# Dealing an expert's rows over the slots of an indirect transfer

## The edit

Before, slot s holds the row of rank s, so an expert with 36 rows fills slots 0 to 35. Now `slot_id` at places 0, 5, 10, ... holds 0 to 15, at 1, 6, 11, ... 16 to 31, and so on: the 80 slots are filled in steps of five. Nothing else knows of the order. One index instruction on GpSimd becomes five.

```diff
 CAP = 80
+DEAL = 5 if CAP % 5 == 0 else 4
...
-            step(pool.iota(iot[:, 0:CAP], [[1, CAP]], base=0, channel_multiplier=0))
+            for turn_ in range(DEAL):
+                step(pool.iota(iot[:, turn_:CAP:DEAL], [[1, CAP // DEAL]], base=turn_ * (CAP // DEAL),
+                               channel_multiplier=0))
```

## What the kernel has to compute

```python
g_idx = jnp.argmax(g_logits, axis=-1)                      # one of 4 groups
...
top_v, top_i = lax.top_k(e_logits, TOP_K_INNER)            # two of its 8 experts
gates = jax.nn.softmax(top_v, axis=-1) * g_prob[:, None]
...
for e in range(N_EXPERTS):                                 # 32
    hid = jax.nn.silu(t @ p["w_gate"][e]) * (t @ p["w_up"][e])      # 1024 -> 256
    out = out + (hid @ p["w_down"][e]) * combine[:, e:e + 1]        # 256 -> 1024
```

## The kernel as it stood

| | |
|---|---|
| time, median of 3 runs | 891.29 us (889.91 to 895.24) |
| the profiled execution | 895.63 us, its span 893.9 us |
| TensorE matmul busy | 826.7 us, 92% of the span |
| GpSimd busy | 145.3 us, 16% |
| DMA | 167.60 MB, mean 188 GB/s over the span |
| of it, the software queue (indirect transfers) | 6144 packets, 9.45 MB |
| reload of one weight part | 1024.0 KB, about 20 us from issue to landing |
| gather of one expert | 8.1 us from issue to landing |
| scatter of one expert | 7.3 us from issue to landing |

### Profiler output for the unedited kernel

One profiled execution on the slowest core, in us unless ns is written; L12 is line 12 of the kernel. 1 busy time (PEld: TensorE's weight loads), 2 busy tenths in 40 slices (PEclk: granted clock), 3 DMA queues, 4 the chain that ended last, 5 costly groups with the idle time before them and its releaser, 6 DMA issues. The chain is left out here.

```text
span 893.9 us, 21582 instructions
## 1 busy us (share of the span) xinstructions
PE 826.7 (92%) x9261; PEld 678.5 (76%) x9261; DVE 339.3 (38%) x761; ACT 220.0 (25%) x497; POOL 145.3 (16%) x173
## 2 busy tenths in 40 slices
PE   5999999999999999999999997799999999888935
PEld 4778777877878888778888885677888887677722
DVE  2897986435630132402223447311121121111116
ACT  4402225434221100212211212122222222221203
POOL 1294100014400000000000000122223323222100
PEclk9999999999999999999999988699999999999978
DMA  9741272122123900511111426599999999999335
GB/s 254 222 123 33 40 206 93 49 69 72 63 95 134 361 11 1 189 50 46 48 48 71 165 71 245 205 357 363 384 386 380 380 395 365 371 363 331 122 109 232
DMA packets 76534, 167.60 MB, mean 188 GB/s; under 512 B 25712, under 2 KB 56560, under 8 KB 63616
## 3 DMA queue, kind: packets, MB, share of 16 engines
q1 hardware_dynamic: 61060, 151.45, 47.7%
q0 software_dynamic: 6144, 9.45, 3.2%
q10 hardware_dynamic: 9276, 5.93, 2.1%
HBM read 158.09 MB, written 17.88 MB: 197 GB/s over the span
## 5 line engine op out<-in xcount | busy, mean ns | idle before, releaser
L941 PE MATMUL bank<-act_a,weight_ring 128*128 128x288 f32 x768 | 191.3, 410 | 1.2 <-ACT act_a L1486 1.2
L941 PEld LDWEIGHTS bank<-act_a,weight_ring 128*128 128x128 f32 x768 | 146.5, 192 | 41.7 <-ACT act_a L1486 1.7
L1229 PE MATMUL bank<-weight_ring,act_b 128*128 128x256 f32 x512 | 114.2, 385 | 0.0
L1229 PEld LDWEIGHTS bank<-weight_ring,act_b 128*128 128x128 f32 x512 | 98.4, 193 | 13.6
L1838 DVE TENSOR_TENSOR region_t<-region_t,bank 128x160 f32<-128x160 f32 (+3 forms) x47 | 15.5, 331 | 138.5 <-PE bank L1406 138.0
L1406 PE MATMUL bank<-region_t,weight_ring 128*64 128x80 f32 x1536 | 57.3, 234 | 6.6 <-DMA weight_ring<-in_w_up 4.7
L1406 PEld LDWEIGHTS bank<-region_t,weight_ring 128*64 128x64 f32 x1536 | 54.6, 139 | 10.6 <-DMA weight_ring<-in_w_up 5.5
L867 POOL DMA_INDIRECT expert_rows<-region_r,scatter_now x32 | 30.1, 941 | 190.9 <-DVE region_r L2344 190.9
L1130 PE MATMUL bank<-weight_ring,region_u 128*128 128x256 f32 x256 | 56.6, 380 | 0.0
L1130 PEld LDWEIGHTS bank<-weight_ring,region_u 128*128 128x128 f32 x256 | 48.4, 190 | 6.5
L1486 ACT ACTIVATE act_a<-bank 128x512 f32<-128x512 f32 (+1 forms) x46 | 22.7, 524 | 124.3 <-PE bank L908 97.2
(11 more groups left out here) (351 smaller groups left out, 1149.1 us busy)
## 6 DMA issues: line engine op xcount, KB each, us to landing
weight_ring<-in_w_up SPq DMA_DIRECT2D x17, 1024.0 KB, 18.5
weight_ring<-in_w_down SPq DMA_DIRECT2D x10, 1024.0 KB, 18.5
weight_ring<-in_w_in SPq DMA_DIRECT2D x8, 1024.0 KB, 8.6
region_g<-in_w_up SPq DMA_DIRECT2D x8, 1024.0 KB
region_g<-in_w_gate SPq DMA_DIRECT2D x8, 1024.0 KB, 21.6
conv_io<-in_w_gate SPq DMA_DIRECT2D x8, 1024.0 KB, 20.8
conv_io<-in_w_down SPq DMA_DIRECT2D x8, 1024.0 KB, 23.7
weight_ring<-in_w_gate SPq DMA_DIRECT2D x7, 1024.0 KB, 20.2
```

The lines of the kernel that those rows point to most:

```text
L941: m = pe.matmul(ps[:, 0:HALF], slot(c)[:, k, P * (mt % 2):P * (mt % 2 + 1)], x[:, k, HALF * h:HALF * (h + 1)], start=(k == 0), stop=(k == ...
L1229: m = pe.matmul(ps[0:L, CW * cc:CW * (cc + 1)], x[:, k, t0:t0 + L], slot(c)[:, k, :], start=(k == 0), stop=(k == KD - 1))
```

## On the chip

Run time went down by 1.4%.

The kernel after takes 879.53 us (median of 4 runs, 877.2 to 882.33); before it took 891.84 us in the same comparison. The ratio is 0.9859, 95% interval [0.9817, 0.9901]: 1.4% faster, 12.3 us by the medians. The profiled execution of after has a span of 877.7 us, against 893.9 us; the one of before took 895.63 us, 3.8 us more than its median, so differences between the two profiles come out larger than 12.3 us.

A forecast was written before the change was run, and what follows sets the result against it. The prediction took TensorE and the weight stream, at nearly the same pace, to bound the expert stage. Some 8 us of late weights plus a microsecond each from last scatter and first gather, about 9 to 10 us, gave 882 us, between 876.5 and 890.

The forecast's parts named there:

- main step: Expert stage: rows loaded on about half the DMA engines delay weights; dealing in steps of five gives every engine its share.
- the weights fall behind slowly: Late expert stage: the weight stream uses up the five sets' lead, then TensorE waits, 10.3 us in all.
- A part of the DMA engines carries most of the rows: Indirect transfers: the loaded half of sixteen engines carries all 9.45 MB of rows; each weight transfer lands with its slowest engine.
- that term, some 8 of 10.3 us: Expert stage: most of TensorE's late-weight waits go; some lateness may stay, as the DMA share is 1.00 already.
- The last scatter was read as eight of sixteen engines busy: Last scatter, alone on the chip: shares of 0.53 and 0.46 taken to mean empty slots leave half the engines without work.
- The last scatter was to take one microsecond in place of two: End of the kernel: the last scatter's two microseconds become one once rows are dealt.
- The first gather was to gain 1 us as well: First gather of rows: gains as much as the last scatter, whose two microseconds become one.
- two terms of a microsecond: The gains forecast for the last scatter, two microseconds becoming one, and for the first gather, as much.
- a main term taken too small: Expert stage: some 8 us of the 10.3 us of late weights were expected to go.
- The rival, gathers that land later: Expert stage: 32 gathers each land 0.3 us too late for their transposes, losing 10 us, 901 us; over 1% slower: 0.04.

## Looking back

### Why the prediction was right in its main step and wrong in others

The cause of the 12.3 us: the rows that the indirect transfers carry lay on few of sixteen blocks of five slots, the fullest with 160 of 1152 rows, and each 1 MB part of the weights landed with the slowest share of it, 25 us after its issue, until TensorE waited for it. Dealt in steps of five, the fullest block has 86 rows, a part lands after 6 to 8 us, and TensorE's waits for weights fall from 10.9 us to none. Two runs show it from both sides. With the rows dealt, but ranks 0 to 4 of each expert left together in one block, the kernel took 893.65 us and parts landed after 25 us again. With the old order and one sixth of the reloaded bytes left out, so that the loaded share could keep up, it took 876.61 us, and no matmul waited for weights. That it is the spread over the partitions as such is ruled out: with filled slots spread evenly, but in whole blocks of five, it took 899.14 us.

The late shares can be counted, since each weight part raises its semaphore sixteen times (medians, from 600 to 800 us). Before, ten counts came within 2.0 us of the first and six came 5.7 to 19.6 us after it, and six of the sixteen blocks have 105 to 160 rows while the ten others have at most 70. With one full block of 160 rows and fifteen of 49 to 80, fifteen counts came within 2.3 us and one after 18.9 us. Dealt in steps of five, all came within 1.4 us.

That a late share is one DMA engine, and that a block of five slots belongs to it, is inferred from these counts, since the records do not name the engine of a packet. The Trainium skill, "DMA: Bandwidth & Descriptors", section "Why a DMA increments its semaphore by 16 and not by 1", says that a transfer runs on the largest number of engines up to 16 that divides the sizes of its outer dimensions, and that the engines finish on their own and the wait needs all of them; an estimate by that rule for 80 slots is 16 engines of five slots each. The run with one full block of five, with its one late count of sixteen, agrees with both halves.

Point by point:

- TensorE waits at the end of the stage because the weights fall behind slowly: right. The waits of 4.7, 3.6 and 2.0 us for up matrices are all gone.
- A part of the DMA engines carries most of the rows, and a weight part lands with the slowest engine: right in kind, though half of the engines were to carry all the rows, and the counts show six late shares of sixteen.
- The size of that term, some 8 of 10.3 us, was too small. The prediction kept back 2 us because the DMA share was 1.00 already. That was the wrong reading: at a share of 1.01 after, the same engines move 401 GB/s where they moved 385. The stage from the first transposes to the last down matmuls is 14.3 us shorter in the profiles, 11.3 us of it idle time.
- The last scatter was read as eight of sixteen engines busy, from a share of 0.53 and 0.46 in two windows of 1 us. This step failed. The two windows moved 143 and 127 GB/s, 0.27 MB or 66 rows of 4 KB, so 66 of 80 slots were filled and not half. After the change, with the rows dealt over all sixteen blocks, the same scatter shows shares of 0.38 and 0.60, so a share of about one half says nothing of how the rows lie. The conclusion on how rows lie held in spite of it, as the runs show, but this row was no evidence for it; as far as it rests on this row, it was right by luck.
- The last scatter was to take one microsecond in place of two, and it did not: from its issue to the end of it in the chain of waits it took 3.62 us before and 4.90 after. That is no effect of the order either, since it took 4.92 us with the old order and one sixth of the reloaded bytes left out, and 3.62 us with the filled slots spread in whole blocks of five.

The chain of waits of before, and then of after, begins with (start us, us, what):

```profile
858.93 3.62 DMA expert_rows<-region_r,scatter_now
```

```profile
842.24 4.90 DMA expert_rows<-region_r,scatter_now
```

- The first gather was to gain 1 us as well; TensorE waited for it 4.3 us before and 4.4 after. It brings only 18 rows; why it did not land sooner was not traced.
- The forecast of 882 us was 2.5 us above the measured 879.53. That it came so near is in part luck: two terms of a microsecond that were not there made up for a main term taken too small.
- The rival, gathers that land later because rows and weights take turns on all engines, did not happen. The view of the gathers' tile says how long they took to land; before:

```profile
DMA to landing us min/median/max: 3.2/7.5/8.7
```

and after:

```profile
DMA to landing us min/median/max: 3.1/6.4/7.3
```

In the median they land a microsecond sooner, and only for the first of them does TensorE wait.

### What to carry to other kernels

When an indirect transfer skips empty slots, where the filled ones lie decides which of the parallel shares of the transfer carry bytes; deal them so that each consecutive sixteenth of the slots has its part. Look at it where such transfers run beside a stream of large loads that is near the pace of the compute: one share that carries two to three times the rows of the others was enough here to delay every load. Signs of it were loads that took 25 us to land and took 6 to 8 us once the rows were dealt, at a mean DMA share of about 1 in both, and counts on one load's semaphore that came up to 20 us apart.

### What the runs showed of the hardware

- A mean DMA share of 1.00 left 4 to 5% unused: 378 GB/s before and 396 GB/s after from 600 to 800 us, at shares of 0.99 and 1.01. The share is a mean over sixteen engines and did not show that six of a load's sixteen shares landed up to 19.6 us after the first.
- The two kinds of transfers are issued by different engines (SyncE and GpSimd) and still delay each other. The Trainium skill, "DMA: Bandwidth & Descriptors", section "Issuing engines are not separate DMA queues", says that transfers of all issuing engines run on the same 16 DMA engines; the trace agrees, since moving five rows of each expert into one block took a weight part's landing from 6.1 to 24.6 us.
- The same sixteen loads of rows on the blocks took 899.14 us with the fullest blocks four apart, and 891.9 us with them side by side. One full block took 893.6 to 895.7 us in each of four places. What makes the first difference is not known; in the profiles TensorE's waits for weights were 14.1 against 10.9 us.
